# Emptying PSUM through side buffers in a hybrid decoder step, with alternating quadrants, relaid S5 rounds and a later GLU

## The chip, the cores and the metric

The kernel runs on the 8 cores of one Trainium2 chip. Every core executes the same program on its own data and none waits for another. The metric is the device time of one execution in microseconds, that of the slowest of the 8 cores. A core has five engines with program queues of their own, which run in order and meet through semaphores: TensorE (PE, with its weight loads as PEld), VectorE (DVE), ScalarE (ACT), GpSimd (POOL) and SyncE (SP), which issues most DMAs.

## What is computed

One layer of a decoder trunk, for a prompt of 1024 tokens and 8 sample sequences of 8 tokens, width 1024, all in fp32:

```python
h = rmsnorm(x, g_pre)
s5_x, s5_z, rw_p, rw_z, pl_x, pl_z, gate_cols = jnp.split(h @ w_in, IN_SPLITS, axis=-1)
y_s5 = gelu(complex diagonal SSM of s5_x, 32 groups x 64 states); y_s5 *= sigmoid(y_s5 @ w_glu)
y_rw = RWKV-7 mixing: s = s * w_t + (s @ -kk_t) (kk_t * a_t)^T + v_t k_t^T; o_t = s @ r_t, 8 heads x 64
y_pl = trailing means over windows 2, 4, 8, 16, minus the input, times pool_w and pool_scale
u_b = (y_b * silu(z_b)) @ w_up_b                       # b = s5, rwkv, pool
merged = sum over b of sigmoid(gates_b) * u_b
x + rmsnorm(merged @ w_o, g_post), and the new states
```

A core computes the recurrent states over the whole prompt up to its own 128 tokens, and the outputs for these 128 and for one sample sequence (8 tokens): OWN = 136 columns.

## The kernel before

**phase_norm** (L181) norms and transposes x and begins the projection.

**phase_project** (L580) projects 13 blocks of 128 channels over all 1032 columns, in units of 384, 384 and 264 columns; every fp32 product is three products of high and low parts (L341 to L343). Between the halves of the units ("steps", two to a unit) stand the S5 rounds b = 0 to 3, ten steps a round: at_step (L569) says at which offset in the round a piece is issued, by the constants of L576 and L577. A round flips the input table (flip), makes the convolution kernel (kernels, two halves, copied out by ScalarE's take_kernels), which SP spreads to the toeplitz tile in 8 DMAs (load_toep), multiplies the inputs u5 in three parts (inputs; each waits for x_used of the part before, VectorE's forward), scans on VectorE, swaps halves by ScalarE DMAs (swap), and multiplies toep and the carried states (outputs). load_u5 (L644) reads the u5 of a round from DRAM in 8 DMAs into one tile, once all outputs of the round before are done (y_mm). The table dtab of a round is rewritten after y_mm of the round before (L765).

**phase_mix** (L1168) does the rest. Two streams share TensorE:
- The RWKV scan goes over 8 tiles of 128 tokens and one sample tile. Slot i issues, in the order of ORDER (L1057), the state products of tile i (w, tw, s), the triangular inverse of tile i+1 (ba, ka, br, X, XT, five levels) and the features of tile i+2 (shift, mu, lora, scan, key, mix, feat). A tile is two halves c of 64 rows and 8 heads of 64; quad (L1984) is one 64x64 product from rows C*rc to output rows C*oc. tw_products (L2090) is the inverse's right-side product, take_tw (L1566) its copy on ScalarE.
- The own items (L1014) are the projections of the own 136 columns: groups of GROUPS (L1009), of 4 or 8 items, each item some 4 or 8 products into one of two PSUM regions (L1036). Kinds are pool_in, z, glu, gate, up0, up1, up2 and pool. own_free says that a region is emptied; item n+2 waits for item n. schedule() (L1108) deals the items' parts over the slots, by rates written by hand. The weights of a group lie in one of two rooms (even, odd); the load of group g waits for the last item of group g-2 (L1298).

ScalarE empties pool_in, z, gate and glu items (L1473). VectorE empties up and pool items (L1643): it multiplies the region by the gate, adds to acc, and frees the region. Every engine goes through the same PLAN in order, so an item's work on an engine stands between the scan steps beside which it was dealt. On GpSimd, whose steps are shift, levels (with "ba"), key, feat and pool_sums (L1429), no own item stands. After slot 8 comes the tail: up1, the output projection, the norm.

## Time and profile before

| | |
|---|---|
| median of 3 runs | 702.89 us (696.23 to 709.34) |
| the profiled execution | 699.25 us |
| its span on the slowest core (core 4) | 697.5 us |
| spans of the 8 cores | 671.0 to 697.5 us |
| PE busy on core 4 | 609.8 us (87%), 7726 instructions |
| DVE, ACT, POOL busy | 415.1, 248.2, 277.0 us |
| DMA | 67.33 MB, mean 97 GB/s |

The span runs from the first to the last instruction of a core; the execution's time has 1.75 us more. Names in a row are the program's tiles, out<-in; L1980 is line 1980. In brackets stands the idle time of the engine before an instruction and what ended it. The prologue and the projection with the S5 rounds take up to about 255 us, the scan with the own items up to about 650, the tail the rest.

### The profile page before, as it was taken

What the parts mean: (1) busy time and instruction counts of PE and PEld (TensorE: products, weight loads), DVE (VectorE), ACT (ScalarE), POOL (GpSimd) and SP (SyncE); (2) the same over time, 40 slices, a digit from 0 to 9 for tenths busy, and PEclk for the clock granted to TensorE, in tenths of its full rate; (3) what the DMA queues carried; (4) which work ended last, traced back from release to release, by engine and by line L of the source; (5) the groups of instructions that cost most, each with busy time, mean ns of one, the idle gap of its engine ahead of it and who ended that gap; (6) DMA issues with size and microseconds to landing.
All of it is one profiled execution on the core that took longest, in us unless ns stands there. A gap on an engine that the chain in (4) does not pass through costs nothing.

```text
span 697.5 us, 18358 instructions; the slowest of 8 cores (671.0 to 697.5 us)
## 1 busy us (share of the span) xinstructions
PE 609.8 (87%) x7726; PEld 561.7 (81%) x7726; DVE 415.1 (60%) x966; ACT 248.2 (36%) x537; POOL 277.0 (40%) x377
## 2 busy tenths in 40 slices
PE   2799998999999965779999989899999799898794
PEld 2789997998898955768888878788888688787693
DVE  3938897558695002755676745757678946523323
ACT  5813131122222114453454428163636037212202
POOL 6712599989850002564333333315252713000000
PEclk9999999699999996998999979999999979778698
DMA  8823333144423259656222104040403020303332
GB/s 261 171 76 129 115 62 81 26 86 83 94 58 68 48 167 283 152 177 107 66 94 91 69 1 158 2 156 3 157 2 127 15 109 3 123 1 122 122 103 96
DMA packets 60722, 67.33 MB, mean 97 GB/s; under 512 B 30856, under 2 KB 45064, under 8 KB 60640
## 3 DMA queue, kind: packets, MB, share of 16 engines
q1 hardware_dynamic: 55968, 65.85, 33.4%
q8 instruction: 61, 1.00, 0.6%
q10 hardware_dynamic: 4672, 0.31, 0.5%
q14 instruction: 21, 0.17, 0.1%
HBM read 56.61 MB, written 8.13 MB: 93 GB/s over the span
## 4 chain that ended last, share of the span: by engine, by line
PE 40%; DVE 11%; ACT 6%; DMA 3%; issue 2%; POOL 0%; DVEq 0%; SPq 0%; ACTq 0%
PE bank L1986 14%; PE bank L1980 10%; PE bank L1976 3%; PE bank L2076 3%; PE bank L2209 2%; DMA own_w_even<-in_w_in 2%; PE bank L2052 2%; PE bank L2162 1%; PE bank L2146 1%; DVE pm L1698 1%; PE bank L1994 1%; PE bank L2068 1%; DMA raw<-projected 1%; ACT L1539 1%; PE bank L2155 1%
## 5 line engine op out<-in xcount | busy, mean ns | idle before, releaser
L341 PE MATMUL proj_ps<-h_hi,w_high 128*128 128x384 f32 (+1 forms) x312 | 106.6, 342 | 0.8 <-PEq L195 0.8
L343 PE MATMUL proj_ps<-h_hi,w_low 128*128 128x384 f32 (+1 forms) x312 | 102.9, 330 | 0.0
L342 PE MATMUL proj_ps<-h_lo,w_high 128*128 128x384 f32 (+1 forms) x312 | 102.9, 330 | 0.0
L1427 POOL TENSOR_TENSOR ab_levels<-ab_t,level_masks 128x512 f32<-128x512 f32 x33 | 48.1, 1485 | 64.7 <-DVE ab_t L1778 64.7
L1980 PE MATMUL bank<-h_ext,own_w_odd 128*128 128x136 f32 (+1 forms) x384 | 60.8, 305 | 2.4 <-DVE gated L1678 2.4
L341 PEld LDWEIGHTS proj_ps<-h_hi,w_high 128*128 128x128 f32 x312 | 61.3, 196 | 1.2 <-ACT proj_out L223 1.1
L342 PEld LDWEIGHTS proj_ps<-h_lo,w_high 128*128 128x128 f32 x312 | 61.5, 197 | 0.0
L1815 DVE TENSOR_TENSOR t_t<-t_t,bank 128x256 f32<-128x256 f32 (+1 forms) x84 | 33.6, 407 | 46.7 <-PE bank L1986 46.2
L343 PEld LDWEIGHTS proj_ps<-h_hi,w_low 128*128 128x128 f32 x312 | 61.3, 197 | 0.0
L1986 PE MATMUL bank<-t_t,x_m 64*64 64x64 f32 x1312 | 56.3, 229 | 2.8 <-ACT x_m L1471 2.4
L1986 PE MATMUL bank<-t_m,ab_levels 64*64 64x64 f32 x1312 | 56.6, 230 | 1.6 <-DVE ak_t L1799 1.1
L1980 PEld LDWEIGHTS bank<-h_ext,own_w_odd 128*128 128x128 f32 x384 | 52.2, 202 | 6.5 <-DVE gated L1678 2.6
L1986 PEld LDWEIGHTS bank<-t_m,ab_levels 64*64 64x64 f32 x1312 | 48.7, 141 | 8.9 <-issue 3.4
L1986 PEld LDWEIGHTS bank<-t_t,x_m 64*64 64x64 f32 x1312 | 48.3, 141 | 8.9 <-ACT x_m L1471 5.4
L1471 ACT ACTIVATE x_m<-bank 128x256 f32<-128x256 f32 (+1 forms) x84 | 31.0, 385 | 52.3 <-PE bank L1986 51.2
L1698 DVE SCALAR_TENSOR_TENSOR pm<-pm,vec,raw 128x128 f32<-128x128 f32 (+1 forms) x81 | 23.8, 359 | 37.5 <-POOL pm L1382 37.2
L1980 PE MATMUL bank<-h_ext,own_w_even 128*128 128x136 f32 x256 | 42.5, 311 | 3.3 <-DMA own_w_even<-in_w_in 3.3
L1405 POOL TENSOR_TENSOR kf<-kf,pm 128x512 f32<-128x512 f32 x9 | 11.4, 1269 | 76.2 <-DVE kf L1730 76.2
L1980 PEld LDWEIGHTS bank<-h_ext,own_w_even 128*128 128x128 f32 x256 | 35.3, 206 | 6.3 <-issue 4.0
L1767 DVE STREAM_TRANSPOSE t_m<-t_t 128x256 f32<-128x256 f32 (+1 forms) x84 | 36.3, 440 | 3.1
L937 ACT ACTIVATE proj_out<-proj_ps 128x384 f32<-128x384 f32 (+1 forms) x27 | 12.4, 459 | 70.9 <-PE proj_ps L343 63.0
L1400 POOL TENSOR_TENSOR kk_b<-pm,vec 128x512 f32<-128x512 f32 x9 | 9.4, 1048 | 56.1 <-DVE pm L1698 56.1
(344 smaller groups left out, 1334.7 us busy)
## 6 DMA issues: line engine op xcount, KB each, us to landing
own_w_odd<-in_w_in SPq DMA_DIRECT2D x5, 2048.0 KB, 10.0
own_w_even<-in_w_in SPq DMA_DIRECT2D x4, 2048.0 KB, 10.6
w_raw<-in_w_in SPq DMA_DIRECT2D x13, 512.0 KB, 4.8
own_w_even<-in_w_up SPq DMA_DIRECT2D x3, 2048.0 KB, 11.0
projected<-proj_out SPq DMA_DIRECT2D x9, 516.5 KB, 5.6
raw<-projected SPq DMA_DIRECT2D x8, 580.5 KB, 5.4
xt<-in_x_window SPq DMA_DIRECT2D x8, 512.0 KB, 9.0
s_u_chunks<-proj_out SPq DMA_DIRECT2D x4, 516.0 KB, 3.3
```

The costliest lines, as they stand in the source:

```text
L341: pe.matmul(out, whi, xhi, start=first, stop=False)
L342: pe.matmul(out, whi, xlo, start=False, stop=False)
L343: return pe.matmul(out, wlo, xhi, start=False, stop=last)
L1427: tt(abm[n], ab, e.lv[:, n:n + 1, :].to_broadcast((P, H, C)), ALU.mult).then_inc(ev["abm"], 1)
L1471: copy = lambda dst, src, **kw: act.activation(dst, src, ACT.Copy, **kw)
L1698: one = stt(out=pm[:, r, 0:n], in0=pm[:, r, 0:n], scalar=v[:, mu + 4 + r:mu + 5 + r], in1=raw[:, r, 1:1 + n], op0=ALU.mult, op1=ALU.add)
L1767: dve.transpose(tm[rows, hs], tts[j % 2][rows, hs]).then_inc(ev["tmn"], 1)
L1815: tt(tts[j % 2][rows, hs], tts[j % 2][rows, hs], q4(AA[q], 1)[rows], ALU.subtract).then_inc(ev["ttn"], 1)
L1976: mm = mm_(region(n), wv[:, m, k], y[:, k, :], **ends)
L1980: mm = mm_(region(n, EXT - first), wv[:, m, k], e.h_ext[:, k, first:EXT], **ends)
L1986: return mm_(bk[C * oc:C * oc + C, col:col + HD], l[C * rc:C * rc + C, h, :], r[C * rc:C * rc + C, h, :], **kw)
L2076: mm = mm_(C0[HD * par:HD * par + HD, b * HD:(b + 1) * HD], l[rows, h, :], r[rows, h, :], start=fresh and b == 0, stop=not fresh, skip_gro ...
```

## The change

- **Side buffers.** Three SBUF tiles of 128 x 136 are added. ScalarE copies up0, up2 and pool items from their region to a side buffer and frees the region; it waits for the buffer's last user three such items back. GpSimd then multiplies by the gate (and for up2 adds to acc), or for pool items multiplies by pool_scale and z. VectorE keeps up1 only.
- **Quadrants.** In tw_products the heads go 0 to 7, and head parity 1 is written to the other half of the output rows: side(c, par) is c for even and 1 - c for odd heads. take_tw reads there.
- **S5 rounds.** Inputs, swaps, outputs and the y store come one step later, the toep load one earlier. The u5 load goes from step 3 to step -6 of its round, into one of two tiles, and waits for the outputs of the round before the last.
- **GLU.** In GROUPS the glu stands after the first gate group. pool_sums follows the group before group 4, so it moves behind that gate group.

```diff
-FLIPS, INPUTS, KERNELS, SWAPS, OUTPUTS = 4, 6, 7, 7, 11
-LOAD_U5, LOAD_TOEP, STORE_Y, ROT_FIRST, ROT_LAST = 3, 9, 14, 4, 11
+FLIPS, INPUTS, KERNELS, SWAPS, OUTPUTS = 4, 7, 7, 8, 12
+LOAD_U5, LOAD_TOEP, STORE_Y, ROT_FIRST, ROT_LAST = -6, 8, 15, 4, 11
...
-                    if b:
-                        sp.wait_ge(y_mm, 3 * b)
+                    if b > 1:
+                        sp.wait_ge(y_mm, 3 * (b - 1))
...
-GROUPS = [("in", B_RW), ("in", B_PLX), ("in", B_S5Z), ("glu", 0), ("in", B_GATE), ("in", B_GATE + 4), ("up", 0),
+GROUPS = [("in", B_RW), ("in", B_PLX), ("in", B_S5Z), ("in", B_GATE), ("glu", 0), ("in", B_GATE + 4), ("up", 0),
...
+        side_out = [sb(f"side{n}", [P, OWN])[:, :] for n in range(3)]
...
+        def side(c, par):
+            return c if par == 0 else 1 - c
...
+                def own(n):                                   # GpSimd
+                    kind, g, m, at = ITEMS[n]
+                    u = side_out[sides.index(n) % 3]
+                    evacuated(pool, n)
+                    if kind == "pool":
+                        scale = VAT["pool_scale"][0] + at
+                        evacuated(pool, n - 4)
+                        ch.after(tt(u, u, v[:, scale:scale + 1].to_broadcast((P, OWN)), ALU.mult))
+                        ch.wait()
+                        tt(y_pool[:, at, :], u, z[:, at, :], ALU.mult).then_inc(ev["side_used"], 1)
+                        side_used(pool, n)
+                        pool.sem_inc(ev["pool_done"], 1)
+                        return
+                    evacuated(pool, gate_items[kind, at])
+                    if kind == "up0":
+                        tt(acc[:, at, :], u, gate[:, at, :], ALU.mult).then_inc(ev["side_used"], 1)
+                    else:
+                        ch.after(tt(u, u, gate[:, at, :], ALU.mult))
+                        ch.wait()
+                        side_used(pool, ITEM_AT["up0", at])
+                        tt(acc[:, at, :], acc[:, at, :], u, ALU.add).then_inc(ev["side_used"], 1)
...
+                    if n in sides:                            # ScalarE
+                        s = sides.index(n)
+                        if s >= 3:
+                            act.wait_ge(ev["side_used"], s - 2)
+                        copy(side_out[s % 3], region(n)).then_inc(done, 1)
+                        return
...
-                        one = copy(half(nzs[i % 2][rows], par), q4(CC[par], 1)[rows], scale=-1.0)
+                        one = copy(half(nzs[i % 2][rows], par), q4(CC[par], 1)[rows_of(side(c, par))], scale=-1.0)
...
-                    for h in (*range(0, H, 2), *range(1, H, 2)):
+                    for h in range(H):
                         par = h % 2
-                        mm = quad(CC[par], c, c, 4 * HD + (h // 2) * HD, tts[i % 2], w_, h, **one)
+                        mm = quad(CC[par], c, side(c, par), 4 * HD + (h // 2) * HD, tts[i % 2], w_, h, **one)
```

## Rows read from the trace of the kernel before

**Rows 1.** Cores: span and mean granted TensorE clock.
```profile
core 4: 697.5 us, clock 0.925
core 7: 671.0 us, clock 0.960
```
**Rows 2.** Table by stage: busy us of PE, PEld, DVE, ACT, POOL; PEclk, DMA share, GB/s.
```profile
100.00:240.00 140.00, 130.57 (x855) 123.89 (x854) 91.45 (x157) 30.73 (x68) 95.27 (x144) 0.93 0.33 66
...
313.00:321.00 8.00, 7.60 (x76) 6.78 (x78) 2.74 (x9) 2.81 (x4) 5.19 (x12) 0.57 1.04 211
321.00:401.00 80.00, 77.76 (x1535) 69.58 (x1532) 56.24 (x141) 35.64 (x83) 27.92 (x20) 1.00 0.25 75
401.00:416.00 15.00, 12.02 (x121) 10.60 (x113) 7.34 (x22) 1.84 (x4) 5.77 (x4) 0.66 0.00 1
...
449.00:457.00 8.00, 6.39 (x98) 5.67 (x94) 6.29 (x16) 0.77 (x2) 1.99 (x2) 0.79 0.01 2
...
550.00:570.00 20.00, 16.70 (x273) 14.79 (x275) 11.89 (x35) 4.07 (x8) 5.86 (x4) 0.74 0.30 106
```
**Rows 3.** TensorE's waits: line, releaser, us in total, times, longest.
```profile
PE s_ps L886 <- DMA s_toep<-s_ebuf: 3.7, 3, 1.7
...
PE bank L1980 <- DMA own_w_even<-in_w_in: 3.3, 1, 3.3
PE s_ps L873 <- DVEq L796: 3.3, 2, 2.1
PE bank L1976 <- DVE acc L1678: 3.0, 1, 3.0
PE s_ps L873 <- DMA s_u<-s_u_chunks: 2.5, 2, 1.7
...
PE bank L1980 <- DVE gated L1678: 2.4, 1, 2.4
...
PE bank L2052 <- DVE rb_t L1809: 1.8, 1, 1.8
PE bank L1968 <- DVEq L1666: 1.5, 1, 1.5
```
**Rows 4.** Groups of instructions, TensorE, 270 to 697: busy us, mean ns.
```profile
L1986 PE MATMUL bank<-w_z,t_t 64*64 64x64 f32 x272 | 21.4, 234 | 0.1
L2076 PE MATMUL bank<-v_t,kC_t 64*64 64x64 f32 x272 | 12.9, 240 | 2.0 <-ACT neg_z L1471 2.0
```
**Rows 5.** Timeline, VectorE and TensorE at the start of slot 2: start, us, what.
```profile
395.78 0.30 DVE L1678 TENSOR_TENSOR acc<-bank,gate 128x136 f32<-128x136 f32 x1 [0.28 <-PE bank L1976]
...
405.23 0.49 DVE L1678 TENSOR_TENSOR acc<-bank,gate 128x136 f32<-128x136 f32 x2
...
405.57 1.73 PE L1976 MATMUL bank<-act_y,own_w_even 128*128 128x136 f32 x6 [2.98 <-DVE acc L1678]
```
**Rows 6.** Groups of instructions, ScalarE and GpSimd: busy us, mean ns.
```profile
L1492 ACT ACTIVATE gate<-bank 128x136 f32<-128x136 f32 x24 | 6.8, 287 | 35.0 <-PE bank L1980 34.9
...
L1442 POOL TENSOR_TENSOR pool_sum<-pool_in 128x142 f32<-128x142 f32 x4 | 1.8, 442 | 0.3
...
L1427 POOL TENSOR_TENSOR ab_levels<-ab_t,level_masks 128x512 f32<-128x512 f32 x33 | 48.1, 1485 | 64.7 <-DVE ab_t L1778 64.7
```
**Rows 7.** Timeline, GpSimd, the features of tile 3.
```profile
388.74 1.27 POOL L1405 TENSOR_TENSOR kf<-kf,pm 128x512 f32<-128x512 f32 x1 [10.03 <-DVE kf L1730]
...
391.43 1.06 POOL L1420 TENSOR_TENSOR kC<-kappa,decay_prod 128x512 f32<-128x512 f32 x1
```
**Rows 8.** Chain that ended last, 300 to 315.
```profile
301.61 11.66 DMA own_w_even<-in_w_in
```
**Rows 9.** Timeline, SP's glu load and TensorE's first glu products.
```profile
285.41 0.42 SPq L1318 DMA_DIRECT2D own_w_odd<-in_s_w_glu  x1
...
299.05 0.86 PE L1972 MATMUL bank<-act_y,own_w_odd 128*128 128x136 f32 x6
```
**Rows 10.** Timeline, TensorE, first wait for x_used.
```profile
109.05 1.60 PE L873 MATMUL s_ps<-s_u,own_w_even 128*128 128x129 f32 x12 [2.07 <-DVEq L796]
```

More of the change, by code:

```diff
@@ L885, in outputs @@
                         o = Q[3][:, q * JO:(q + 1) * JO]
-                        pe.matmul(o, toep[:, g, :], u5[:, g, J0:J5], start=True, stop=False)
+                        pe.matmul(o, toep[:, g, :], u5s[b % 2][:, g, J0:J5], start=True, stop=False)
                         mm = pe.matmul(o, dtab[:, g, 1:L + 1, :].rearrange("p t c -> p (t c)"), hprev[:, g, :], start=False, stop=True)
@@ L1266, in evacuated, with side_used @@
             eng.wait_ge(own_free[n % REGIONS], n // REGIONS + 1)
+        sides = [n for n, x in enumerate(ITEMS) if x[0] in ("up0", "up2", "pool")]
+        gate_items = {(f"up{(GROUPS[g][1] - B_GATE) // KT}", at): n for n, (kind, g, m, at) in enumerate(ITEMS) if kind == "gate"}
+        def side_used(eng, n):
+            eng.wait_ge(ev["side_used"], sides.index(n) + 1)
         def begin_state(i, c):
@@ L1459, in _ @@
                         shift(*args)
+                    elif name == "own":
+                        if args[0] in sides and args[1] == parts_of(args[0]) - 1:
+                            own(args[0])
                     elif name == "key":
@@ L1474, in own @@
                     kind, g, m, at = ITEMS[n]
-                    if kind.startswith("up") or kind == "pool":
+                    if kind == "up1":
                         return
@@ L1490, in own @@
                         if before:
[L1491 removed]
+                            side_used(act, ITEM_AT[order_of_up[before - 1], at])
                         act.activation(gate[:, at, :], region(n), ACT.Sigmoid).then_inc(done, 1)
@@ L1659, in own @@
                                 tt(act_y[:, q, :], y5in[:, q, :], g5[:, q, :], ALU.mult).then_inc(ev["y5_done"], 1)
[L1660 removed]
+                    elif kind == "up1":
                         dve.wait_ge(ev["own_mm"], n + 1)
[L1662 to L1685 removed]
+                        evacuated(dve, gate_items[kind, at])
+                        if at:
+                            dve.wait_ge(ev["merged"], at)
+                        tt(gu[:, :], region(n), gate[:, at, :], ALU.mult).then_inc(done, 1)
+                        evacuated(dve, n)
+                        side_used(dve, ITEM_AT["up2", at])
+                        tt(acc[:, at, :], acc[:, at, :], gu[:, :], ALU.add).then_inc(ev["merged"], 1)
                 y5in = y5raw[:, :, :, :].rearrange("p b t j -> p b (t j)")
[L1688 removed]
                 def shift(k, third):
```

36 lines of the change are left out of this document (5 added, 31 removed).

## Prediction

> **What bounds the kernel now.** I read the spans of the cores first [rows 1]. They lie up to 26.5 us apart, though every core runs the same program, and the longer one was granted the lower clock: time is lost in waits and in what the clock does around them. The table by stage [rows 2] says where. In 321 to 401 TensorE is busy 77.8 of 80 us at clock 1.00, with VectorE at 56, ScalarE at 36 and GpSimd at 28: TensorE is the bound, and an edit is worth what it takes off TensorE's work or off its waits. The granted clock is one of two levels, 1.2 or 2.4 GHz, so a stretch of T us at mean clock c lost (1-c) x T to the low level: 9.8 us in 100 to 240, and 3.4, 5.1, 1.7 and 5.2 us in the four short stretches. Last come TensorE's waits by releaser [rows 3]. Those of the S5 rounds lie in the first stretch, and each of the four short ones holds or follows one of the others.
>
> **Part 1, the inverse's right-side product.** tw_products (L2090) runs 17 times, 8 products each, two instructions a product. All 16 use one quadrant of the array, since oc equals rc. The 272 instructions take 21.4 us. The 272 of to_state's first product keep their rows and change the output half from one product to the next; they take 12.9 us [rows 4]. After the change tw_products has that pattern. Price: 21.4 - 12.9 = 8.5 us. From below it is 0, if changing the bank as well undoes it. I take 7.5, since TensorE then meets other engines' waits a little sooner. ScalarE's copies of the result keep their size and only read other rows. The Trainium skill (TensorEngine Tiling (Array Packing), Instruction Overhead) puts some 60 cycles on each matmul, which speaks against gains from packing. As an estimate from that page alone, 124 cycles at 2.4 GHz are 52 ns an instruction where 79 ns are spent now, so the sum would hold 7.3 us; the row's 47 ns lies below that floor, and the row decides.
>
> **Part 2, up and pool items through side buffers.** An own item fills one of two PSUM regions, and TensorE may start item n+2 when item n is out. VectorE empties up and pool items in its program order. At the start of a slot it runs the next tile's features and first inverse without a break, and the multiply that frees the region comes behind: item 24's at 395.8, item 25's only at 405.2, and TensorE starts again at 405.6 after 3.0 us [rows 5]. Slot 6 has the same wait (2.4 us), the pool items a shorter one (1.5 us): 6.9 us [rows 3]. After the change ScalarE copies the region out, and its queue there holds nothing that waits for the chain. Three side buffers are enough for items 25, 26 and 27, the largest run, before GpSimd has used one. Next late are the products that need the chain itself. In slot 2 the turn needs only ab, and own items, turns, tw and s products fill the time to ak, so nothing stays. In slot 6 the turn needs rb, which ends one multiply (0.3 us) before the region comes free; VectorE loses four such operations ahead of it (1.2 us), so 2.4 - 0.3 - 1.2 = 0.9 us stays. Slot 7, without up items, waits 1.8 us for rb today [rows 3]. Gain: 6.9 - 0.9 = 6.0 us.
>
> Its costs. ScalarE gets 20 copies at 287 ns [rows 6], 5.7 us over 200 us and more in which it is busy under half [rows 2]: hidden. VectorE is rid of 28 operations of about 0.3 us [rows 5], some 8.5 us. GpSimd gets 8 + 16 + 8 = 32 operations of 128x136; the nearest row is 128x142 at 442 ns [rows 6], so 14.1 us. It has the room [rows 2], but its queue is in program order too. Its features of tile k+1 (kf, kappa, kC) now stand behind the slot's last up item. In slot 1 that item is ready at 395.8 [rows 5], and the features ran from 388.7 to 392.5 [rows 7]: they move back some 7.5 us, to 400.2, and the key products that want them come right then. There is no cover left in slots 1 and 5. In slot 3 the fourth pool copy waits on ScalarE, with the X copies behind it, until GpSimd is through four level masks of 1.485 us [rows 6] and the first pool item. If those covers are short, each costs up to 2 us: 0 to 6 us, of which I take the middle, 3. The Trainium skill (GPSIMD Engine Reference, Engine selection) sends elementwise work to VectorE, as two inputs run about twice as slow on GpSimd. Row and rule agree in kind (442 against 300 ns here); by the rule the 14.1 us would be 7 on VectorE, but in the very queue for which TensorE waits.
>
> **Part 3, glu later.** Weights alternate between two rooms, and a group's load waits for the group two before it. The 2 MB of the first gate group are issued at 301.6 and take 11.7 us [rows 8] with only the glu's 16 parts to hide under: 3.3 us of wait [rows 3]. With the gate group first, its 2 MB go out where the glu's did, at 285.4, and are wanted where the glu started, at 299.0 [rows 9]: 13.6 us for a load of 11.7. The glu's own 1 MB then has 32 parts ahead of it. The 2 MB after that have the glu's parts to hide under, but these now straddle the start of slot 0, where 16 parts stretch over a whole chain. 1 us of wait is left for the first load, so 2.3 us are gained. Moved along are the glu's VectorE work and pool_sums: 37 small GpSimd operations, at most 16 us at 442 ns [rows 6], now between the features of tile 1 and the shift and level masks of slot 0, which could be late by up to 5 us there. I count 0, since GpSimd is two thirds idle [rows 2], and keep 5 for the range. SP's wait for pool_sums now stands ahead of tile 3's raw load, which waits for that tile's predecessor anyway.
>
> **Part 4, the S5 rounds.** TensorE waits 3.7 us for the toep loads, 3.3 for VectorE's x_used and 2.5 for the u5 loads, 9.5 in all [rows 3]. u5 gets a second buffer and its load comes 9 steps earlier: gone. The toep load is issued a step earlier and used a step later, and ScalarE's second kernel copy now precedes the swap that held it up; the longest toep wait is 1.7 us and a step is a projection of about 2: gone. For x_used the first wait, 2.1 us [rows 10], gets one step more of cover, but VectorE's forward work stays as long: 1.0 left. Against it stands dtab, which is written after the last output, a step later, for kernels at the same step; three projections and a flip still cover its three operations, narrowly, and its price would be under 1 us in each of three rounds, 0 here. Gain 8.5 us. SP's other stores and loads move by no more than a step.
>
> **The clock.** The stretches touched lost 9.8 + 3.4 + 5.1 + 1.7 + 5.2 = 25.2 us [rows 2]. From below nothing comes back, since low stretches may only move; from above all of it. I take half, 12.6: in 401 to 416 the fall follows a wait that goes, but slot 7 and the end keep their waits.
>
> **Sum.** 7.5 + (6.0 - 3.0) + 2.3 + 8.5 + 12.6 = 33.9 us. The profiled execution took 699.25 us (span 697.5 and 1.75 around it), so it would take 665.4. The median of the three runs, 702.89, is 3.6 above it: I forecast 669 us.
>
> **Rivals.**
> (a) The clock does not come back. The low stretches differ from core to core, so they may be tied only loosely to these waits: 21.3 us gained, 682.
> (b) The waits move: in slots 2 and 6 TensorE waits for VectorE's chain itself. For it speaks slot 7's 1.8 us for rb. Against it, item 25's multiply is alone behind the chain in slot 2. Without the 6.0 us and about 5 of clock, 680.
> (c) The quadrants do nothing, because shared rows or the two banks keep the products apart: 676.5. The row of to_state speaks against it.
> (d) Slower: GpSimd's order. Its features come late in every slot with up items, the key products and the merges wait, and the clock falls with each wait. To end 2% slower this has to cost 34 + 14 = 48 us, or 12 us in each of four slots; I find 2 at most in each of three.
>
> **How the numbers follow.** Forecast 0.58, (a) 0.16, (b) 0.10, (c) 0.06, two of these together, within 2%, 0.06, (d) 0.04. About 2% is what a measurement of this kernel can tell from no change. The range goes down by the other half of the clock (12.6) and by the costs of parts 1 to 3 left out (1 + 3 + 1), to 652; it goes up to (a) and beyond by the 5 us of part 3 and 2 of part 4, to 689. Both ends together leave out some 2 in 10. Faster by over 2%, below 688.8, takes the forecast, (a), (b) and (c) less a little for their tails: 0.85. Within 2%: 0.11. Slower: 0.04.
>
> **What would show it.** Part 1: the w_z,t_t group near 12.5 us. Part 2: no TensorE wait for a VectorE multiply, and its cost as GpSimd's kf starting well after VectorE's kf. Part 3: no wait for own_w_even; one for own_w_odd would be the new one. Part 4: toep and u5 gone from the waits. The clock: 100 to 240 nearer 1.00 than 0.93. I would be wrong if TensorE waited for GpSimd's kC or masks, or if the granted clock stayed where it is.

## The result and the profile after

The changed kernel takes 702.89 us (median of 20) against 700.61 us (median of 20) for the kernel before on the same chip; the ratio is 1.0074, 95% interval 1.0046 to 1.0103. It is 0.7% slower, some 5 us and within 2%, where 669 us had been forecast. The profiled execution shows this at the cores first:

```profile
core 0: 698.8 us, clock 0.920
...
core 4: 692.7 us, clock 0.937
...
core 7: 691.6 us, clock 0.937
```

Before, the cores lay 26.5 us apart [rows 1]; now they lie within 10 us, all at the slow end. It is so in the other executions too: on average 20 to 24 us apart before, 12 now. TensorE's waits on core 0, its slowest (line and releaser: us in total, times, longest), answer to [rows 3]:

```profile
PE bank L2170 <- ACT tanh_w L1547: 14.2, 1, 14.2
PE s_ps L845 <- DVEq L763: 13.3, 4, 5.7
PE bank L2018 <- DVE bC L1783: 11.0, 5, 4.7
...
PE bank L2010 <- DVE t_m L1791: 7.5, 2, 6.9
...
PE proj_ps L341 <- POOL w_low L727: 2.8, 1, 2.8
```

The waits of [rows 3] for the toep and u5 loads, for own_w_even, for acc and gated are gone from this list, as was meant. Three others grew, to 13.3, 11.0 and 7.5 us on this core, and all three end with VectorE; in the kernel before they were 1.1 us (for the table etab), 3.0 (for bC) and 0.5 (for t_m) in the mean over the cores. The first row, ScalarE's tanh ahead of phase 2, was there before (13.6 us on core 0).

The groups of TensorE that answer to [rows 4] (core 0; busy us, mean ns), and the table by stage that answers to [rows 2]:

```profile
L2010 PE MATMUL bank<-w_z,t_t 64*64 64x64 f32 x272 | 11.9, 224 | 1.2 <-issue 1.1
...
L2100 PE MATMUL bank<-v_t,kC_t 64*64 64x64 f32 x272 | 11.8, 226 | 4.0 <-ACT neg_z L1507 4.0
```

```profile
97.00:255.00 158.00, 138.75 (x885) 131.48 (x886) 96.48 (x157) 31.96 (x70) 96.09 (x145) 0.89 0.26 56
321.00:401.00 80.00, 70.51 (x1336) 62.76 (x1334) 54.46 (x124) 36.85 (x87) 39.88 (x57) 0.96 0.29 92
...
410.00:420.00 10.00, 5.32 (x140) 4.71 (x143) 9.86 (x13) 1.05 (x3) 7.26 (x5) 0.83 0.01 2
550.00:570.00 20.00, 15.26 (x317) 13.69 (x316) 17.69 (x34) 2.94 (x9) 16.06 (x21) 0.83 0.01 2
```

The S5 stretch runs at clock 0.89, where it had 0.93. Between 410 and 420 TensorE is busy 5.3 of 10 us while VectorE is busy all the time and GpSimd 7.3.

To compare programs whose cores drift apart I cut each profiled execution in two: the S5 stretch, from the start of the first flip (L845) to phase 2's first product (L2146 before, L2170 after), and the rest. The numbers of the two stretches are means over the eight cores, TensorE's busy time and clock too; core 0 went from 97.95 to 265.56 before and from 96.89 to 281.37 after. The last column is the mean span of a core, over the cores and over all the executions that the ratio uses; for the kernel before, which ran again beside each set of programs, it came to 685.2 us beside the four parts alone, 685.8 beside the after_ programs and mend, 686.3 beside mend_shift, mend_noq, mend_inputs6 and dummy, and 684.1 beside the rest; beside the changed kernel itself its cores are not on record.

```
program            ratio [interval]          S5 stretch  clock   rest   clock  PE busy (rest)  core mean
before                                          166.6    0.930   422.5  0.932   375.8          684-686
changed kernel     1.0074 [1.0046, 1.0103]      179.4    0.890   417.8  0.935   363.0            694.8
q_only             0.9959 [0.9914, 1.0004]      165.2    0.936   417.4  0.936   368.0            681.2
side_only          0.9843 [0.9803, 0.9883]      166.6    0.927   413.3  0.950   366.9            677.8
glu_only           0.9948 [0.9901, 0.9996]      166.6    0.929   423.7  0.931   374.6            687.9
s5_only            1.0103 [1.0072, 1.0133]      179.1    0.896   420.8  0.932   374.8            697.9
after_old_s5       0.9869 [0.9807, 0.9932]      165.6    0.945   417.4  0.938   363.4            680.4
after_feat_first   0.9966 [0.9918, 1.0015]      179.3    0.891   410.9  0.946   361.2            687.4
after_sums_early   0.9959 [0.9912, 1.0006]      179.7    0.868   413.7  0.929   366.3            687.1
mend               0.9705 [0.9626, 0.9784]      163.4    0.945   404.7  0.955   359.9            666.4
mend_shift         0.9701 [0.9631, 0.9771]      169.4    0.912   404.8  0.955   360.5            668.0
mend_noq           0.9771 [0.9683, 0.9858]      168.5    0.910   404.9  0.955   366.3            670.0
mend_noglu         0.9750 [0.9682, 0.9817]      165.4    0.932   402.6  0.959   357.7            666.8
mend_inputs6       0.9717 [0.9659, 0.9775]      168.0    0.940   403.0  0.958   359.8            669.5
order7             0.9771 [0.9697, 0.9846]      173.5    0.919   402.6  0.958   358.8            674.1
outputs11          0.9793 [0.9713, 0.9872]      172.3    0.927   406.0  0.949   362.6            674.2
order6             0.9610 [0.9532, 0.9688]      163.2    0.944   404.2  0.956   359.9            663.4
dummy              none                            168.0    0.919   415.5  0.950   368.1            680.1
```

The ratios and the last column leave out executions in which the cores of one die were granted a lower clock and took over 1% longer, or which took over 1.5% more than the fastest; by this measure the profiled execution of the kernel before is such a one (cores 4 to 7 at a median clock of 0.926 against 0.947) and so are three of dummy's four, so that dummy has no ratio, while on cores 0 to 3 alone the two stretches took 164.7 and 421.2 us in the kernel before and 179.9 and 419.6 in the changed one.

How far to trust a stretch: the S5 rounds are the same in mend, mend_shift, mend_noq and mend_noglu, and the stretch took 163.4 to 169.4 us. The four programs with the change's rounds agree within 0.6. For the rest, dummy is a warning: it is the kernel before with useless multiplies added, and its rest is 7.0 us shorter, with a clock of 0.950 against 0.932.

### The profile page after: what moved, and what is told of

Its sections match the earlier page's. It is cut to its first block, busy times and chain, and to the rows that moved or that the text cites. A ratio compares the mean times of both kernels' runs of the same rounds, so it can differ in the third digit from the quotient of the medians.

```text
span 698.8 us, 18410 instructions; the slowest of 8 cores (688.9 to 698.8 us)
## 1 busy us (share of the span) xinstructions
PE 591.4 (85%) x7726; PEld 544.9 (78%) x7726; DVE 424.5 (61%) x938; ACT 254.9 (36%) x557; POOL 295.0 (42%) x409
## 4 chain that ended last, share of the span: by engine, by line
PE 29%; DVE 13%; ACT 8%; issue 5%; POOL 4%; DMA 1%; POOLq 0%; DVEq 0%; ACTq 0%
PE bank L2010 9%; PE bank L2004 6%; PE bank L2000 3%; PE bank L2100 2%; DVE pm L1722 2%; PE bank L2233 2%; PE bank L2018 1%; PE bank L2186 1%; PE bank L2170 1%; ACT L1573 1%; DMA raw<-projected 1%; DVE beta L1777 1%; ACT L1581 1%; DVE t_m L1791 1%; ACT neg_z L1507 1%
## 5 line engine op out<-in xcount | busy, mean ns | idle before, releaser
L2004 PE MATMUL bank<-h_ext,own_w_odd 128*128 128x136 f32 (+1 forms) x448 | 69.5, 300 | 0.0
L1438 POOL TENSOR_TENSOR ab_levels<-ab_t,level_masks 128x512 f32<-128x512 f32 x33 | 46.7, 1442 | 47.2 <-DVE ab_t L1802 47.2
L2004 PEld LDWEIGHTS bank<-h_ext,own_w_odd 128*128 128x128 f32 x448 | 59.3, 197 | 4.4 <-issue 1.3
L2010 PEld LDWEIGHTS bank<-t_m,ab_levels 64*64 64x64 f32 x1312 | 47.3, 138 | 15.9 <-DVE t_m L1791 9.0
L2010 PE MATMUL bank<-t_t,x_m 64*64 64x64 f32 x1312 | 54.3, 223 | 5.1 <-ACT x_m L1507 4.8
L2010 PEld LDWEIGHTS bank<-t_t,x_m 64*64 64x64 f32 x1312 | 46.1, 135 | 11.4 <-ACT x_m L1507 8.1
L1722 DVE SCALAR_TENSOR_TENSOR pm<-pm,vec,raw 128x128 f32<-128x128 f32 (+1 forms) x81 | 30.1, 434 | 38.1 <-POOL pm L1393 37.8
L727 POOL TENSOR_TENSOR w_low<-w_raw,w_high 128x1024 fp32r<-128x1024 f32 x10 | 24.3, 2439 | 28.4 <-ACT w_high L926 28.1
L2004 PE MATMUL bank<-h_ext,own_w_even 128*128 128x136 f32 x192 | 30.1, 301 | 0.0
L308 PE MATMUL hT<-ident,xn 128*128 128x128 f32 (+1 forms) x72 | 12.4, 333 | 17.3 <-DVE xn L279 9.7
## 6 DMA issues: line engine op xcount, KB each, us to landing
own_w_even<-in_w_up SPq DMA_DIRECT2D x3, 2048.0 KB, 11.9
```

The lines of the kernel that those rows point to most:

```text
L727: pool.tensor_tensor(wlo[n % R], wst[n % R], whi[n % R].bitcast(F32), ALU.subtract).then_inc(lo_done, 1)
L1438: tt(abm[n], ab, e.lv[:, n:n + 1, :].to_broadcast((P, H, C)), ALU.mult).then_inc(ev["abm"], 1)
L1722: one = stt(out=pm[:, r, 0:n], in0=pm[:, r, 0:n], scalar=v[:, mu + 4 + r:mu + 5 + r], in1=raw[:, r, 1:1 + n], op0=ALU.mult, op1=ALU.add)
L2004: mm = mm_(region(n, EXT - first), wv[:, m, k], e.h_ext[:, k, first:EXT], **ends)
L2010: return mm_(bk[C * oc:C * oc + C, col:col + HD], l[C * rc:C * rc + C, h, :], r[C * rc:C * rc + C, h, :], **kw)
```

## The parts alone

The kernel before with one part of the change at a time, each with the part's lines of the diff and no others.

**q_only**, the quadrants:

```diff
-for h in (*range(0, H, 2), *range(1, H, 2)):
-    mm = quad(CC[par], c, c, ...)
+for h in range(H):
+    mm = quad(CC[par], c, side(c, par), ...)
```

> The kernel before with the quadrants of the inverse's right-side product alone. Theory 1 (the parts add up and each wait costs what its row says): the profile of the changed kernel has the w_z,t_t group at 12.0 us where the kernel before had 21.4, nothing else is late because of it, so 9 us come off and some of it is met by other engines: 692 to 694 against 700.6 for the kernel before, ratio 0.988 to 0.991. Theory 2 (the granted clock takes back what is gained, so that no removed work shortens the program): group at 12 us all the same, ratio 0.997 to 1.003.

The group fell to 12.7 us at 235 ns, TensorE's busy time in the rest by 7.8 us, its length by 5.1. By the slowest core it is 0.4%, 2.9 us, between the ranges of the two theories, and the interval takes in nothing as well as 6 us; the core mean gives 4.0 us. Part of what is missing from theory 1, 3.4 us, stands in the waits of core 0: 3.7 us for neg_z (2.3 before), 3.4 for x_m (2.4) and 5.4 for key_rnorm_rows (4.4). TensorE is at the end of its work sooner and meets ScalarE.

**side_only**, the side buffers:

```diff
+if n in sides:
+    copy(side_out[s % 3], region(n)).then_inc(done, 1)     # ScalarE
+elif name == "own": own(args[0])                            # GpSimd: up and pool multiplies
```

> The kernel before with the side buffers on ScalarE and GpSimd alone. Theory 1: the multiplies' waits go (6.9 us), but GpSimd's last up item ahead of its features pushes them onto VectorE's features, both run at once and slow each other down (VectorE's seven operations take 8.5 us where they took 3.6), and TensorE waits 4.7 us for bC in each of slots 2 and 6. Net 0 to 3 us slower: 700 to 704 against 700.6, ratio 0.999 to 1.005. Theory 2 (the bC waits come from other parts of the change, which shift the phase of the engines): no bC wait over 1.5 us, 693 to 695, ratio 0.989 to 0.992.

Half of theory 1 held: the bC waits are there with this part alone (10.4 us in all, 4.7 each in slots 2 and 6). But the kernel is 1.6% faster, 11 us, better than either theory had it; the core mean gives 7.4 us. VectorE is rid of the multiplies in every slot, TensorE's busy time falls by 8.9 us though it does the same work, and the clock of the rest rises from 0.932 to 0.950. I had counted the waits of two slots and left out the clock of the rest. That VectorE's relief is what raises the clock is not shown: dummy, where VectorE keeps all its multiplies, has the same 0.950 in its profiled execution.

**glu_only**, the glu a group later:

```diff
-("glu", 0), ("in", B_GATE),
+("in", B_GATE), ("glu", 0),
```

> The kernel before with the glu items one group later alone. Theory 1: pool_sums falls behind the features of tile 1 and ahead of tile 2's shift in GpSimd's order; VectorE's mix of tile 2 waits for that shift and TensorE for the inverse behind it, 6.9 us at the start of slot 0; own_w_even's 3.3 us of wait goes. Net 3 to 4 us slower: 703 to 705 against 700.6, ratio 1.003 to 1.007. Theory 2 (the 6.9 us came from the side buffers or the S5 rounds): no wait for t_m, 696 to 698, ratio 0.993 to 0.997.

The wait for t_m is there (7.5 us, 6.9 in one piece), own_w_even's is gone, and the rest is 1.2 us longer. The ratio, 0.9948, is in theory 2's range; the wait was placed right, but its price is not to be seen on the slowest core. In the core mean it is: 687.9 us against 685.2, 2.7 us longer. The waits say the same: over the cores t_m's grew by 6.3 us, own_w_even's 4.1 us went and 0.4 us for own_w_odd came, 2.6 in all.

**s5_only**, the S5 rounds:

```diff
-FLIPS, INPUTS, KERNELS, SWAPS, OUTPUTS = 4, 6, 7, 7, 11
-LOAD_U5, LOAD_TOEP, STORE_Y, ROT_FIRST, ROT_LAST = 3, 9, 14, 4, 11
+FLIPS, INPUTS, KERNELS, SWAPS, OUTPUTS = 4, 7, 7, 8, 12
+LOAD_U5, LOAD_TOEP, STORE_Y, ROT_FIRST, ROT_LAST = -6, 8, 15, 4, 11
```

> The kernel before with the S5 rounds of the change alone (constants and the second u5 buffer). Theory 1: the inputs and swaps that come a step later close a loop, input product, VectorE's forward and rotate_back, the table etab, and the flips of the next round, which stay where they were; each round gets some 4 us longer. Phase 2 starts 15 us later than in the kernel before, so 714 to 716 against 700.6, ratio 1.019 to 1.022, with about 13 us of TensorE wait for etab ahead of the flips. Theory 2 (phase 1 was late in the changed kernel because another part changed the granted clock or the memory layout): no such wait, 692 to 700, ratio 0.988 to 1.000.

The stretch is 12.5 us longer on average and the ratio 1.0103, 7 us: below the 14 to 16 expected, as the time is that of the slowest core and the slow cores grew less: the stretch took 159.9 to 174.8 us by core before and 175.5 to 183.2 now. The core mean, over all the executions, is 12.7 us longer, which is what the stretch grew by. With after_old_s5 below, this is the part that made the change a loss.

**The four together.** Multiplied, the four ratios give 0.985, and the whole is 1.0074: 2.2%, some 15 us, that the parts alone do not explain. In the core mean the parts add up to 4.0 us lost (-4.0, -7.4, +2.7, +12.7), and the whole lost some 9 (694.8 against 684 to 686). So part of the gap is the measure: in the kernel before single cores are far slower than the others, and what slows the fast cores shows in the time only in part. The other 5 us are from parts that act on each other, and were not taken apart.

## What each new wait is made of

**after_old_s5**: the changed kernel with the constants and the one u5 buffer of before.

> The changed kernel with the S5 rounds of before (constants, one u5 buffer), all other parts kept. Theory 1 (the closed loop of the S5 rounds): from the first flip to phase 2 the eight cores take 166.6 us on average again and not 179.4, no etab wait over 1 to 2 us, and the ratio to the kernel before falls from 1.007 to about 0.989 (0.984 to 0.993). Theory 2 (the clock or other waits give the S5 time back in phase 2): the first stretch is 13 us shorter but the rest gets longer, ratio 1.000 to 1.007.

Theory 1, in place and size: the stretch is back at 165.6 us and the ratio at 0.9869. So the other three parts together are a gain of 1.3%.

**after_feat_first**: GpSimd's features of the next tile ahead of the fifth up item of slots 1 and 5.

```diff
+late, held = (ITEM_AT["up0", 4], ITEM_AT["up2", 4]), []
 elif name == "own":
-    own(args[0])
+    held.append(args[0]) if args[0] in late else own(args[0])
 elif name == "feat":
     feat(*args)
+    while held: own(held.pop())
```

> The changed kernel with one thing moved: in slots 1 and 5 GpSimd runs its features of the next tile ahead of the fifth up item's multiply, not behind it. Theory 1 (contention: GpSimd's three feature multiplies run at the same time as VectorE's seven and both slow down): GpSimd's kf starts some 6 us earlier, VectorE's features take 3.6 us again where they take 8.5, the two waits of 4.7 us for bC are gone or under 1.5 us, 8 to 10 us off the changed kernel, ratio to the kernel before 0.993 to 0.998. Theory 2 (VectorE's chain of slots 2 and 6 is late for another reason, a late rnorm or state, and its long multiplies are a mark of the low clock or of DMA traffic): the multiplies stay long, waits stay, ratio 1.004 to 1.010.

Here are VectorE's features and TensorE's wait at the start of slot 2 in the kernel before (timelines of core 0: start, us, what):

```profile
396.78 0.69 DVE L1747 TENSOR_TENSOR kk_b<-kk_b,bank 128x512 f32<-128x512 f32 x1
...
398.11 0.17 DVE L1750 COPY alpha<-kk_b 128x8 f32<-128x8 f32 x1
...
399.71 0.69 DVE L1759 TENSOR_TENSOR bC<-beta,decay_prod 128x512 f32<-128x512 f32 x1
...
400.46 0.69 PE L1994 MATMUL bank<-alpha,beta 64*64 64x64 f32 x32 [0.35 <-DVE bC L1759]
```

And in the changed kernel, with GpSimd:

```profile
410.05 0.69 DVE L1771 TENSOR_TENSOR kk_b<-kk_b,bank 128x512 f32<-128x512 f32 x1
410.77 0.85 DVE L1773 TENSOR_TENSOR alpha<-kk_b,decay_prod 128x504 f32<-128x504 f32 x1
411.54 1.24 DVE L1774 COPY alpha<-kk_b 128x8 f32<-128x8 f32 x1
412.69 0.68 DVE L1775 TENSOR_TENSOR beta<-kk_b,a 128x512 f32<-128x512 f32 x1
413.41 1.63 DVE L1777 TENSOR_TENSOR beta<-beta,decay_inv 128x512 f32<-128x512 f32 x1
414.96 1.02 DVE L1778 COPY decay_end<-decay_prod 128x8 f32<-128x8 f32 x1
416.02 2.55 DVE L1783 TENSOR_TENSOR bC<-beta,decay_prod 128x512 f32<-128x512 f32 x1
...
410.61 0.47 POOL L1480 TENSOR_TENSOR acc<-side,gate 128x136 f32<-128x136 f32 x1 [5.86 <-ACT side L1507]
411.04 1.71 POOL L1416 TENSOR_TENSOR kf<-kf,pm 128x512 f32<-128x512 f32 x1
412.82 1.67 POOL L1424 TENSOR_TENSOR kappa<-kf,decay_inv 128x512 f32<-128x512 f32 x1
414.57 1.39 POOL L1431 TENSOR_TENSOR kC<-kappa,decay_prod 128x512 f32<-128x512 f32 x1
415.92 2.10 POOL L1393 TENSOR_TENSOR pm<-raw 128x1152 f32<-128x1152 f32 x1
...
418.62 1.13 PE L2018 MATMUL bank<-alpha,beta 64*64 64x64 f32 x32 [4.67 <-DVE bC L1783]
```

And with GpSimd's features moved ahead:

```profile
406.46 0.69 DVE L1777 TENSOR_TENSOR kk_b<-kk_b,bank 128x512 f32<-128x512 f32 x1
407.18 0.84 DVE L1779 TENSOR_TENSOR alpha<-kk_b,decay_prod 128x504 f32<-128x504 f32 x1
407.95 2.08 DVE L1780 COPY alpha<-kk_b 128x8 f32<-128x8 f32 x1
...
411.46 0.69 DVE L1789 TENSOR_TENSOR bC<-beta,decay_prod 128x512 f32<-128x512 f32 x1
...
407.45 2.54 POOL L1393 TENSOR_TENSOR pm<-raw 128x1152 f32<-128x1152 f32 x1
...
412.20 0.69 PE L2024 MATMUL bank<-alpha,beta 64*64 64x64 f32 x32 [1.84 <-DVE bC L1789]
```

In the first, VectorE's seven operations take 8.5 us where those of the kernel before take 3.6. A copy of 8 elements takes 1.2 us and ends with GpSimd's kf (412.75), the next one with kC (415.96), the bC multiply half a microsecond after the 2.1 us subtraction. The second beta multiply too ends half a microsecond after kappa, while the first, which began just ahead of kappa, keeps its 0.68. With three GpSimd operations out of the way it is 5.7 us, and what is left is one copy of 2.08 us that ends with the one GpSimd operation still there. TensorE's wait in slot 2 falls from 4.67 to 1.84 us, in slot 6 from 4.65 to 2.9, and the rest by 6.9 us. The ratio, 0.9966, is in theory 1's range, but neither the features nor the waits came down as far as it said.

**after_sums_early**: `n + 1 == FIRST_OF[4]` becomes `n + 1 == FIRST_OF[3] + 2`, so that pool_sums is where it was in GpSimd's order.

> The changed kernel with pool_sums dealt out behind the second gate item, so that GpSimd runs it ahead of the features of tile 1, as before the change. Theory 1 (its 37 operations hold up the shift of tile 2, and behind it VectorE and TensorE): the 6.9 us wait for t_m at the start of slot 0 is gone, 5 to 7 us off the changed kernel, ratio to the kernel before 0.998 to 1.002. Theory 2 (the glu's own VectorE work, five operations now in slot 0, is what makes t_m late): wait 3 us or more remains, ratio 1.004 to 1.009.

Theory 1: no t_m wait over 1.7 us, the rest 4.1 us shorter, the ratio down by 1.1%. The chain of the changed kernel at slot 0 (core 0; GpSimd, VectorE, TensorE):

```profile
345.55 0.60 POOL L1460 TENSOR_TENSOR pooled<-pooled,pool_in 128x128 f32<-128x128 f32 x1
346.12 0.26 POOL L1461 TENSOR_TENSOR pooled<-pooled,pool_sample 128x8 f32<-128x8 f32 x1
346.70 2.11 POOL L1393 TENSOR_TENSOR pm<-raw 128x1152 f32<-128x1152 f32 x1 [0.33 <-POOL pooled L1461]
...
348.84 5.66 DVE L1722 SCALAR_TENSOR_TENSOR pm<-pm,vec,raw 128x128 f32<-128x128 f32 x6 [2.54 <-POOL pm L1393]
...
354.87 0.45 DVE L1791 STREAM_TRANSPOSE t_m<-t_t 128x256 f32<-128x256 f32 x1
...
355.37 1.97 PE L2010 MATMUL bank<-t_m,ab_levels 64*64 64x64 f32 x32 [6.93 <-DVE t_m L1791]
```

pool_sums runs from 330.2 to 346.4; the shift behind it frees VectorE's mix, whose six operations then run beside GpSimd's level masks and take 0.94 us each.

**mend**: these three mends at once, with the u5 double buffer and its early load kept and the toep load a step early.

> The changed kernel with the three mends at once: GpSimd's features ahead of the fifth up item, pool_sums ahead of tile 1's features, and the S5 steps of before but with the two u5 buffers, the u5 load nine steps earlier and the toep load one step earlier. Theory 1 (three separate causes that add up): 13 to 15 us from the S5 rounds, 8 to 10 from bC, 5 to 7 from t_m off 705, and 2 to 4 for the u5 and toep waits: 668 to 677, ratio 0.955 to 0.966. Theory 2 (the clock takes back half of what the waits give): 681 to 688, ratio 0.972 to 0.982.

0.9705 lies between the two theories' ranges, and its interval reaches into both. The three single mends are worth 14, 8 and 8 us; their ratios add up to 0.965, some 4 us below the 0.9705, and its interval takes that in. So the three causes are separate within what can be told, and nothing is to be seen of the further 2 to 4 us for the u5 and toep waits: the toep wait is still there (3.6 us in the mean over the cores, 3.3 before).

## Contention, tested by itself

**mend_shift**: the up items wait for the shift of the tile after next too (`while held` behind `shift(*args)`).

> The version with the three mends, and in slots 1 and 5 GpSimd's up items from the fifth on now come behind the shift of the tile after next as well, not only behind the features. Theory 1 (contention, VectorE's small copies end only when the GpSimd operation that runs ends): with the shift's 2.1 to 2.5 us subtraction ahead of VectorE's features, their copy of 8 elements takes 0.2 us where it took 2.1, the bC waits of slots 2 and 6 fall from 2.9 to 1.5 us or less, 2 to 4 us off the version with three mends: ratio to the kernel before 0.964 to 0.970, which is about as much as can be told apart. Theory 2 (the remaining 2.9 us are the chain itself, the copies' length is a mark of something else): waits stay at 2.9, ratio 0.968 to 0.975.

In slot 2 theory 1 is exact: VectorE's features take 3.6 us again, the copy 0.17, the bC wait 0.45 us.

```profile
395.20 0.17 DVE L1780 COPY alpha<-kk_b 128x8 f32<-128x8 f32 x1
...
397.55 0.69 PE L2024 MATMUL bank<-alpha,beta 64*64 64x64 f32 x32 [0.45 <-DVE bC L1789]
...
538.72 1.14 PE L2024 MATMUL bank<-alpha,beta 64*64 64x64 f32 x32 [2.78 <-DVE bC L1789]
```

In slot 6 the wait stays at 2.8 us (1.4 in the kernel before), as the last full tile has two more GpSimd multiplies (bonus) among its features, and they still run beside VectorE's. The total is the same as mend's, where 2 to 4 us had been expected.

**dummy**: the kernel before, with GpSimd multiplies that nobody needs.

```diff
 shift(*args)
+if args[0] in (4, 8):
+    pool.wait_ge(ev["s_sb"], 2 * (args[0] - 3) + 2)
+    for _ in range(4): ch.after(tt(dum, dum, dum, ALU.mult)); ch.wait()
```

> The kernel before with nothing changed but four extra GpSimd multiplies of 128x512 in slots 1 and 5, of a tile of their own that nobody else reads, started when VectorE has the new state and begins its features. The work of the kernel is otherwise the same. Theory 1 (contention between GpSimd and VectorE): VectorE's seven feature operations of slots 2 and 6 take 7 to 9 us where they took 3.6, TensorE waits 4 to 5 us longer in each of the two, 8 to 10 us in all, ratio 1.008 to 1.015. Theory 2 (in the changed kernel they were long because of the low clock, or because of what GpSimd's features share with them in data): features stay at 3.6 us, ratio 0.997 to 1.004.

```profile
400.23 5.35 POOL L1466 TENSOR_TENSOR dum<-dum 128x512 f32<-128x512 f32 x4 [0.57 <-DVE state L1846]
...
401.23 0.69 DVE L1755 TENSOR_TENSOR kk_b<-kk_b,bank 128x512 f32<-128x512 f32 x1
401.95 1.21 DVE L1757 TENSOR_TENSOR alpha<-kk_b,decay_prod 128x504 f32<-128x504 f32 x1
403.09 1.00 DVE L1758 COPY alpha<-kk_b 128x8 f32<-128x8 f32 x1
404.01 0.68 DVE L1759 TENSOR_TENSOR beta<-kk_b,a 128x512 f32<-128x512 f32 x1
404.72 1.41 DVE L1761 TENSOR_TENSOR beta<-beta,decay_inv 128x512 f32<-128x512 f32 x1
```

The cause is shown: nothing but a busy GpSimd makes the features 5.7 us long instead of 3.6, and the wait for bC grows from 0.35 to 2.4 us in slot 2 and from 1.4 to 2.1 in slot 6, where the multiplies came late and met the last feature alone. The size was over-expected (7 to 9 us). The total does not bear out the price: 695.4 us median against 700.4, and the mean over the cores was 680.1 to 683.6 us in all four executions, where the kernel before had 685.4 to 695.4 in all eleven. The waits explain why it is not longer: over the cores bC's grew by 2.7 us, but those for acc and gated, which come behind it, fell by 1.1 and 0.7, so less than 1 us was left to pay. Why the program became 4 to 6 us shorter is open. What the run shows is the stretching, not what it costs.

**mend_noq**: mend_shift with the order and quadrant of before in the right-side product.

> The version with three mends and the early shift, but with the quadrants of the right-side product as in the kernel before. Theory 1 (9.4 us of TensorE time are on the path): 6 to 9 us slower than with them, ratio to the kernel before 0.974 to 0.982. Theory 2 (in most slots TensorE then waits for the other engines anyway, as the run with the quadrants alone moved the time by 0.4%): 0 to 3 us slower, ratio 0.966 to 0.972.

Open between the two: the ratio, 0.9771, is in theory 1's range and 0.007 above mend_shift's, but the intervals overlap; the core mean is 2.0 us longer, and the rest has 5.8 us more of TensorE work and is not longer (404.9 and 404.8 us).

## The S5 rounds taken apart

Four relayings with everything else as in mend_shift, to find which constant did it. The etab wait is that of a round's flips for its input table; x_used is that of an input product for VectorE's forward work. **mend_inputs6** has the change's steps, but INPUTS 6 and SWAPS 7:

> As the run before, with the S5 steps of the changed kernel except that inputs stay at step 6 and swaps at 7 (outputs 12, kernels 7, toep load 8, y store 15). Theory 1 (what closed the loop in the changed kernel is the distance from the inputs to the next round's flips, eight steps there instead of seven are what it needs): no etab wait beyond 1 or 2 us, no toep wait, only VectorE's x_used (3.3 us) left; flip 0 to phase 2 takes 160 to 163 us on average. Theory 2 (the later outputs close it, as dtab is written behind the last output and the flips of the next round stand ahead of that output on TensorE): etab or dtab waits of 2 us and more in three rounds, the stretch takes 168 us or more.

Theory 1 was mine and fell: on average 5.4 us of etab waits and 7.3 of x_used waits. From VectorE's timeline I took that the output, now in the step of the next round's first flip, stands behind that flip on TensorE. **order7** (all steps of the change) and **order6** (INPUTS 6, SWAPS 7) put it ahead; **outputs11** keeps INPUTS 7 and takes the outputs back to 11:

```diff
+if at_step(step, OUTPUTS, 3): outputs(...)      # take_y(...) on ScalarE
 if at_step(step, FLIPS, 2): flip(...)           # take_es(...) on ScalarE
 if at_step(step, KERNELS, 2): kernels(...)
-if at_step(step, OUTPUTS, 3): outputs(...)
```

> The mended version (features and shift early, pool_sums early) with all S5 steps of the changed kernel (inputs 7, outputs 12), but inside a step the outputs, and ScalarE's copy of them, now stand ahead of the flips and not behind. Theory 1 (the closed loop runs through TensorE's order: flips of the next round wait for etab, the round's last output stands behind them in the same step, dtab waits for that output, and VectorE's whole next round for dtab): with the output ahead, the 9 to 13 us of waits for etab fall to 3 us or less, flip 0 to phase 2 takes 168 us or less on average where it took 179, ratio to the kernel before 0.965 to 0.980. Theory 2 (the inputs' step alone closes the loop, input product, forward, rotate_back, etab, flips): the etab waits stay at 8 us or more, the stretch at 175 to 180 us, ratio 0.985 to 0.995.

> As order7, with inputs at step 6 and swaps at 7 as in the kernel before. Theory 1 (the order of output and flips): of the 7 us of etab waits and 7 us of x_used waits that the version with inputs 6 and outputs 12 had, 3.3 us of x_used stay, as in the kernel before, the toep waits are gone as the outputs are a step later: 162 to 166 us for the stretch at clock 0.94, ratio 0.960 to 0.972. Theory 2 (the outputs' step, not the order inside it): waits of 10 us or more in all, ratio 0.970 to 0.980.

> The mended version with the inputs and swaps of the changed kernel (7 and 8) and the outputs where they were (11, y store 14). Theory 1 (order of outputs and flips): the last output is a step ahead of the flips again, so etab waits are 3 us or less; instead the outputs come one step closer to the swaps and wait for hdone, 1 to 3 us in a round. Theory 2 (the inputs' step alone closes the loop): etab waits of 8 us or more as in the changed kernel, flip 0 to phase 2 at 175 to 180 us.

```
S5 stretch, us (waits: etab + x_used and u5 + output)
                                                 inputs 6                 inputs 7
output behind the flips (step 12)                168.0 (5.4+7.3+0.2)     179.4 (11.0+0.8+2.4)
output ahead of the flips (step 12)              163.2 (2.6+6.4+0.1)     173.5 (8.5+0.0+3.2)
output a step earlier (11)                       163.4-169.4 (1.1+4.3+3.6)   172.3 (5.1+0.3+5.8)
before (one u5 buffer)                           166.6 (1.1+5.3+3.3)
```

The stretch is the mean over the cores, and in brackets are TensorE's waits between 96 and 245 us by line (L845, L873, L886), means over the cores too; the upper right cell is the changed kernel, the one below the middle left is mend to mend_noglu with mend's waits. Both theories hold a part. In order7 the etab waits are theory 2's and the ratio is theory 1's, and neither had the stretch; in outputs11 the etab waits, 5.1 us, lie between the two. The inputs' step costs 10 to 11 us in the first two rows, the output behind the flips 5 to 6 in either column. The second is no larger than what one program's stretch varies by, but the etab waits move with it (by 2.5 to 2.8 us), and the core mean, which rests on more executions, says the same: 6.1 us for the order (669.5 and 663.4), 10.7 for the inputs' step (674.1 and 663.4). With inputs at 7 each program also has the 2.8 us wait for w_low that stood hidden behind the first x_used wait before. The waits and the timelines fit a loop that runs through VectorE: input product, forward, swap, rotate_back, etab, flip, copy, next input product; the rest of the cycle is dtab, which needs the round's last output. Core 0 of the changed kernel, VectorE and TensorE:

```profile
134.29 1.95 DVE L755 TENSOR_TENSOR s_ebuf<-s_ebuf,s_ta 128x1024 f32<-128x1024 f32 x1
139.09 3.15 DVE L752 TENSOR_TENSOR s_dtab<-par_tile 128x1152 f32<-128x1152 f32 x1 [2.85 <-PE s_ps L887]
...
136.44 1.09 PE L845 MATMUL s_ps<-ident,s_ebuf 128*128 128x128 f32 x4 [5.73 <-DVEq L763]
137.32 0.45 PE L886 MATMUL s_ps<-s_u,s_toep 128*128 128x17 f32 x2
```

etab ends at 136.2, the flip starts at once, the output at 137.3 behind it, and only then dtab. In the kernel before the last output (131.2) came ahead of the flip (134.2) and dtab began at 132.2:

```profile
132.17 2.08 DVE L752 TENSOR_TENSOR s_dtab<-par_tile 128x1152 f32<-128x1152 f32 x1 [3.33 <-PE s_ps L887]
...
134.15 0.60 PE L845 MATMUL s_ps<-ident,s_ebuf 128*128 128x128 f32 x4
```

order6 is the best version: 672.0 us median against 698.75, ratio 0.961. It keeps every part of the change but the later inputs and swaps, and adds three things: GpSimd's features and shift ahead of the late up items, pool_sums early, and the output ahead of the flips.

**mend_noglu**: mend_shift with the glu at its old place.

> The version mend_shift (S5 steps of before, two u5 buffers, side buffers with GpSimd's features and shift early, quadrants) with the glu items at their old place and pool_sums where the kernel before had it. Theory 1: the later glu is worth the 3.3 to 9 us of own_w_even wait that the cores of the kernel before showed, so without it the version is 3 to 6 us slower, ratio to the kernel before 0.974 to 0.980. Theory 2 (the wait is met by the load of the group after next, or by the clock): 0 to 2 us slower, ratio 0.969 to 0.974.

Waits of 1.8 to 6.3 us for own_w_even are back, 2.8 in the mean over the cores, and the rest is 402.6 us against 404.8. The ratio, 0.975, is in theory 1's range, but its interval (0.9682 to 0.9817) takes in mend_shift's 0.9701, and the core mean is no longer (666.8 and 668.0). The later glu is worth nothing that these runs can show.

## Why the prediction was wrong

33.9 us were to be gained and some 5 were lost. (The range's lower end comes to 651.4 by its own terms, not 652, which changes nothing.)

**What bounds the kernel.** TensorE with its waits and its clock: right, and the three waits that grew are TensorE's. The prediction took from it that an edit is worth the waits it removes, and asked too little what VectorE and GpSimd do in that time.

**Part 1.** The group was put at 12.9 us and came to 11.9: right. The step "I take 7.5, since TensorE then meets other engines' waits a little sooner" was mis-sized: alone the part gave 2.9 us (0 to 6) by the slowest core, 4.0 by the core mean and 5.1 in the profiled rest, and 3.4 us went to longer waits for ScalarE.

**Part 2.** The 6.9 us of waits went, and with 0.45 us left in slot 2 there was no hidden second one. The step that failed is "they move back some 7.5 us, to 400.2, and the key products that want them come right then": the move was right in size, but the cost was looked for with the reader of GpSimd's features. It fell on VectorE's own features, beside which they now ran: 4.9 us more in slot 2 and 4.0 in slot 6, with 9.3 us of TensorE waits where the kernel before had 1.7 and I took 3 in all as the cost. The Trainium skill (GPSIMD Engine Reference, Key points) says that GpSimd shares its SBUF interfaces with VectorE and contends with VectorE instructions in a 2-port mode or with two SBUF inputs. The trace agrees for the copies (0.17 us to 2.08) and for the multiplies of two SBUF tiles (0.69 to 2.55), and the multiply that reads PSUM (kk_b, bank) stayed at 0.69; so did a two-input one that began ahead of the GpSimd operation beside it (beta<-kk_b,a, 0.68). The same page had been used for the price of GpSimd's operations and not for this. As a whole the part was better than forecast, alone 11 us by the slowest core and 7.4 by the core mean; how much of that is the clock's, and why, is open.

**Part 3.** The step that failed is "which could be late by up to 5 us there. I count 0, since GpSimd is two thirds idle": it was 6.9 us, in the place named, and undoing it gave 8 us. An idle share says nothing of an engine that works in order; 16 us of small operations stood ahead of a 2 us shift that two engines needed. The gain of 2.3 us can't be seen either (mend_noglu).

**Part 4.** Forecast 8.5 us gained, measured 12.8 us lost in the stretch. Two steps failed. That for x_used the first wait "gets one step more of cover" looked at TensorE's wait alone; the step that covers it pushes VectorE's round, and its end, etab, was not in the sum at all though the flips stayed at step 4. And "three projections and a flip still cover" dtab counted distance in steps, not the order inside the step, where the output had got behind a flip. The u5 and toep waits did go, but they had no price: order6, without them, still waits 9.1 us in the rounds against 9.7 before, now for VectorE. From this I take it that the loop through VectorE sets the pace of the rounds and that a load wait inside its slack costs little; order6's stretch, 163.2 us against 166.6, is no further off than one program's varies.

**The clock.** 12.6 us were to come back. Low time by the table is (1 - 0.930) x 166.6 + (1 - 0.932) x 422.5 = 40.4 us before and 46.9 after: 6.5 lost. With the waits mended (order6) it is 26.9, 13.5 us back. That is near the 12.6, but it does not prove the rule of one half: dummy, where no wait was mended, had 34 us of low time, 6 less than the kernel before. What failed in the changed kernel is the term before it: waits were not removed but replaced.

**Rivals.** (b) named the right kind, waits that move to VectorE's chain, and priced it at 11 us in slots 2 and 6 alone. (d), GpSimd's order, took place twice, but was priced at 2 us at most in each of three slots, against the 48 us that it would need to end 2% slower. What made the kernel slower was none of them: the S5 rounds, which were counted as a gain without a rival of their own. The forecast's range, 652 to 689, had no case in which part 4 loses.

## What to carry to other kernels

In a loop laid out by hand, walk the whole cycle of the engine that works in order, with each step's position inside its step, before pricing a wait on TensorE; moving a consumer later to cover its wait also moves everything behind it. When work is moved to GpSimd, look at what VectorE runs at the moment it lands, not only at who needs the result: two-input multiplies and small copies pay for it. And ask of every block placed in a queue what short, urgent operation comes next.

## What the hardware showed that I had not expected

A VectorE copy of 8 elements took 0.17 us alone and up to 2.08 us beside GpSimd, ending with the GpSimd operation that ran. GpSimd's operations stretched as well (kf 1.27 to 1.71 us, kC 1.06 to 1.39). And the same S5 program took 163.4 to 169.4 us in four profiled executions, at mean clocks from 0.945 to 0.910: a difference of a few us between two profiles of this kernel says little until several programs with the same part agree, or the means over many executions do.
